# Attention steps moved one place behind the projection segments in an eight-core encoder block

## Chip, cores and metric

One Trainium2 chip, all 8 of its cores, the same program on each. Every core handles 1024 of the 8192 tokens, with a halo on either side. The metric is the device time of one execution in microseconds, taken on the slowest core; a result is the median of several executions.

## The reference, cut to what matters

```python
h = rms_norm(x, attn_norm_w)
q, k, v, gate_b, gate_c, u = split(h @ w_in)        # 1024 | 256 | 256 | 1024 | 1024 | 1024
attn = banded_attention(q, k, v, sinks)             # 8 heads of 128, 2 kv heads, |t-s| <= 128, ALiBi, sink logit
conv = gate_b * dwconv3(gate_c * u, mix_w, mix_b)   # centred depthwise convolution of width 3
x = x + concat(rms_norm(attn), rms_norm(conv)) @ w_out
h = rms_norm(x, ffn_norm_w)
x = x + (silu(dwconv3(h @ w_gate)) * (h @ w_up)) @ w_down
return rms_norm(x, final_norm_w)
```

The attention is computed in blocks of 128 queries, each against 3 key blocks of 128. The softmax has one more term, the sink.

## The kernel before, in words

All activations lie transposed in SBUF, features on the partitions and tokens along the free dimension. There is no scheduler: each engine has its own program, written out in order (`sp_program`, `pool_program`, `pe_program`, `act_program`, `dve_program`), and they meet only through semaphores. An engine takes its instructions strictly in that order, so whatever stands behind a waiting instruction waits too.

The change concerns the stage in which the input projection and the attention run together. The projection is cut into 32 blocks of 128 output features (8 of q, then 8 groups of u, gate_c and gate_b), and each block into 3 **segments** of 342 or 343 tokens: `NSEG` = 96 segments of 16 matmuls (`seg`, L490), into PSUM banks 0 to 3 in turn. VectorE reads each segment out (`seg_out`: L912 for q, L920 for u, L924 for gate_c, L928 for gate_b) and counts `seg_ev`; segment x waits for the read-out of segment x-4.

Between the segments run `NATT` = 72 attention tiles, 9 per head (eight of 128 queries, the ninth of 2). All engines walk the same loop over **steps** x. Step x begins tile n = x - 8 (`AO` = 8) and goes on with older ones:

- TensorE: `scores(n)` (L509, L511, and a mask product L515 for the tiles at the edges of the core's tokens, bank 4 or 5), `turn(n-2)`: three transposes of the probabilities into bank 6 (L525), `mix_values(n-3)`: three products with v into bank 7 (L540), then segment x.
- VectorE: the read-out of segment x-1, `score_min(n)` (L943, the row minimum of the negated scores), `turned_out(n-2)` (L951, the copy out of bank 6), `probabilities(n-1)` (L957 reciprocal, L961 multiply).
- ScalarE: `exp_scores(n)` (L762), `values_out(n-3)` (L770 the scaled copy, L772 the square for the RMSNorm of the attention).

The waits that tie them: `turn` waits for `pn` (L961 of its tile) and `ptc` (the copy of the tile before it); `mix_values` waits for `ptc` of its tile and for `ave`, the `values_out` of the tile before it; `values_out` for `pv_mm`; `exp_scores(n)` for `smin`, the minimum of tile n; `probabilities` for `s_exp`.

From step 24 on the segments belong to the convolution groups, nine steps each (group g has steps 24+9g to 32+9g; the phase is (x-24) mod 9). In phase 6 ScalarE does `middle_tap` (L778) behind its attention work, and VectorE `first_tap` (L965) behind its own. In phase 7 VectorE leaves out the segment's read-out and does `last_tap` (L970) and, in the same function, the scale by the row's RMSNorm factor (L973). In phase 8 it first reads out the two segments left over (L928, which multiply into the convolution's result and so need it scaled). ScalarE squares and copies the finished convolution (`conv_out`, L784, L785): thirds 0 and 1 in phase 8, third 2 in the phase 0 that follows. Six groups (steps 24 to 77) run beside attention tiles in full.

After the last tile TensorE forms the attention's column sums (L546, step 84), ScalarE their inverse root, and VectorE scales the eight attention blocks (`norm_mix`, L977), one per step from step 86. The output projection (`out_mm`, L552) begins behind segment 95 and waits for all eight. The rest (output projection, feed-forward network, final norm) isn't touched.

Of the kernel before, what the change touches and what calls it, by code (L numbers as in the profile page):

```python
# [5 lines left out]
F32 = mybir.dt.float32  # L6
BF16 = mybir.dt.bfloat16
# [42 lines left out]
YCV = CUBUF + 4116  # L50
R1SQ = YCV + 4104
JUNK = R2 + 16452
PBUF = JUNK + 1540
PN = PBUF + 3080
PT = PN + 1536
BIAST = PT + 1536
KMASK = BIAST + 6144
SQC = KMASK + 2816
# [29 lines left out]
NSEG = 3 * len(W_BLOCKS)  # L88
NATT = 72
AO = 8  # L90
# [56 lines left out]
class Mem:  # L147


    def __init__(self, arena, ps):  # L150
        self.arena = arena
        self.ps = ps
        cv = self.view
        self.ident = cv(SM_IDENT, [128], BF16)
        self.ones = cv(SM_ONES, [128], BF16)
        self.par = cv(SM_PAR, [NPAR], F32)
        self.st = cv(SM_ST, [128], F32)
        self.hf = cv(SM_HF, [2], F32)
        self.onesf = cv(SM_ONESF, [128], F32)
        self.epsT = cv(SM_EPS, [1], F32)  # L160
        self.h1T = cv(H1T, [16, EXT], BF16)
        self.qT = cv(QT, [8, NQ], BF16)
        self.kT = cv(KT, [2, 1408], BF16)
        self.vtok = cv(VTOK, [11, 256], BF16)
        self.sq = cv(SQ, [8, NQ], BF16)
        self.rstdbc = cv(RSTDBC, [2, NQ], F32)
        self.r1bc = cv(R1BC, [1284], F32)
        self.kraw = cv(KRAW, [2, EXT], F32)
        self.vraw = cv(VRAW, [11, 256], F32)
        self.xb = [cv(MIXT + 2568 * i, [642], F32) for i in range(NXB)]  # L170
        self.mixT = cv(MIXT, [16, NQ], BF16)
        self.wob = cv(WBUF, [8, 16, 128], BF16)
        self.wkv = cv(WBUF, [16, 512], BF16)
        self.u_sb = cv(UBUF, [1029], F32)
        self.cu = cv(CUBUF, [1029], F32)
        self.ycv = cv(YCV, [1026], F32)
        self.r1sq = cv(R1SQ, [1029], F32)
        self.junk = cv(JUNK, [385], F32)
        self.pf = [cv(PBUF, [385], F32), cv(PBUF + 1540, [385], F32)]
        self.pn = [cv(PN, [384], BF16), cv(PN + 768, [384], BF16)]  # L180
        self.pt = [cv(PT, [3, 128], BF16), cv(PT + 768, [3, 128], BF16)]
        self.biasT = cv(BIAST, [8, 384], BF16)
        self.kmask = cv(KMASK, [1408], BF16)
        self.sqc = cv(SQC, [6, NQ], BF16)
        self.acc1 = cv(ACC1, [1408], F32)
        self.sqx = [cv(SQX + 2568 * i, [642], F32) for i in range(3)]
        self.ln1 = cv(LN1, [1284], F32)
        self.xres = cv(XRES, [16, NQ], F32)
        self.h2T = cv(H2T, [16, NQ], BF16)
        self.sqt = cv(GBUF, [NQ], F32)  # L190
        self.acc = cv(ABUF, [NQ], F32)
        self.r2bc = cv(R2BC, [NQ], F32)
        self.actb = [cv(ACT0, [GRP, 1024], BF16), cv(ACT0 + 22528, [GRP, 1024], BF16)]
        self.gub = cv(GUB, [6, 16, 128], BF16)
        self.wdb = [cv(WDB, [GRP, 512], BF16), cv(WDB + 11264, [GRP, 512], BF16), cv(ACT0, [GRP, 512], BF16),
                    cv(ACT0 + 11264, [GRP, 512], BF16)]
        self.gbuf = cv(GBUF, [NQ], F32)
        self.abuf = cv(ABUF, [1024], F32)
        self.sq3 = [cv(GBUF, [512], F32), cv(GBUF + 2048, [512], F32)]
        self.acc3 = [cv(ABUF, [512], F32), cv(ABUF + 2048, [512], F32)]  # L200
        self.r3bc = [cv(R2BC, [512], F32), cv(R2BC + 2048, [512], F32)]
        self.yt = [None, cv(H2T, [16, 256], F32), cv(H2T + 16384, [16, 128], F32), cv(H2T + 24576, [16, 128], F32)]
# [232 lines left out]
def pe_program(e, m, s):  # L435
# [83 lines left out]
    def turn(n):  # L519
        hq, i, nq = att(n)  # L520
        e.wait_ge(s.pn, n + 1)
        if n >= 1:
            e.wait_ge(s.ptc, n)
        for kb in range(3):
            ins = e.transpose(out=m.psb(6)[:, kb, 0:nq], in_=m.pn[n % 2][0:nq, 128 * kb:128 * kb + 128],  # L525
                              identity=m.ident[0:nq, 0:nq])
        ins.then_inc(s.t_mm, 1)

    def mix_values(n):
        hq, i, nq = att(n)  # L530
        g = hq // 4
        if n == 0:
            e.wait_ge(s.vn, 1)
        e.wait_ge(s.ptc, n + 1)
        if n >= 1:
            e.wait_ge(s.ave, 2 * n)
        for kb in range(3):
            j = i - 1 + kb
            nk = 128 if j < 10 else 2
            ins = e.matmul(ps[:, 7 * 512:7 * 512 + nq], lhsT=m.vtok[0:nk, j, 128 * g:128 * g + 128], rhs=m.pt[n % 2][0:nk, kb, 0:nq],  # L540
                           start=(kb == 0), stop=(kb == 2))
        ins.then_inc(s.pv_mm, 1)
# [17 lines left out]
    for x in range(NSEG):  # L560
        if 0 <= x - AO < NATT:
            scores(x - AO)
        if 0 <= x - AO - 2 < NATT:
            turn(x - AO - 2)
        if 0 <= x - AO - 3 < NATT:
            mix_values(x - AO - 3)
        if x == NATT + AO + 4:
            e.wait_ge(s.ave, 2 * NATT)
            for k in range(3):
                column_sums(0, k, 4 + k)  # L570
        if x == 2:
            x_sums()
        seg(x)
# [141 lines left out]
def act_program(e, m, s):  # L715
# [83 lines left out]
    for x in range(NSEG + 1):  # L799
        if 0 <= x - AO < NATT:  # L800
            exp_scores(x - AO)
        if 0 <= x - AO - 3 < NATT:
            values_out(x - AO - 3)
        if x == NATT + AO + 5:
            e.wait_ge(s.st_mm, 3)
            e.activation(out=m.rstdbc[:, 0, :].rearrange("p (a b) -> p a b", a=3, b=SEG), in_=m.thirds(4, 0, SEG), func=AF.Ln,
                         scale=1.0 / 1024, bias=m.epsT).then_inc(s.st_ln, 1)
            e.wait_ge(s.st_ln, 1)
            e.activation(out=m.rstdbc[:, 0, :], in_=m.rstdbc[:, 0, :], func=AF.Exp, scale=-0.5).then_inc(s.st_ln, 1)
        if x > 24 and (x - 24) % 9 == 0:  # L810
            conv_out((x - 24) // 9 - 1, 2)
        if x >= 24 and (x - 24) % 9 == 6:
            middle_tap((x - 24) // 9)
        if x >= 24 and (x - 24) % 9 == 8:
            conv_out((x - 24) // 9, 0)
            conv_out((x - 24) // 9, 1)
    for k, bk in enumerate((7, 3, 2)):
        e.wait_ge(s.st_mm, 3 + k + 1)
        e.activation(out=m.rstdbc[:, 1, SEG * k:SEG * (k + 1)], in_=ps[:, bk * 512:bk * 512 + SEG], func=AF.Ln,
# [59 lines left out]
def dve_program(e, m, s):  # L879
# [66 lines left out]
    def turned_out(n):  # L946
        hq, i, nq = att(n)
        e.wait_ge(s.t_mm, n + 1)
        if n >= 2:
            e.wait_ge(s.pv_mm, n - 1)  # L950
        e.tensor_copy(out=m.pt[n % 2][:, :, 0:nq], in_=m.psb(6)[:, 0:3, 0:nq]).then_inc(s.ptc, 1)  # L951

    def probabilities(n):
        hq, i, nq = att(n)
        r = st[0:nq, ST_RCP + n % 3:ST_RCP + n % 3 + 1]
        e.wait_ge(s.s_exp, n + 1)
        e.reciprocal(out=r, in_=st[0:nq, ST_DEN + n % 3:ST_DEN + n % 3 + 1]).then_inc(s.rcp, 1)  # L957
        e.wait_ge(s.rcp, n + 1)
        if n >= 2:
            e.wait_ge(s.t_mm, n - 1)  # L960
        e.tensor_scalar_mul(out=m.pn[n % 2][0:nq, :], in0=m.pf[n % 2][0:nq, 0:384], scalar1=r).then_inc(s.pn, 1)  # L961

    def first_tap(g):
        e.wait_ge(s.tap1, g + 1)
# [3 lines left out]
    def last_tap(g):  # L968
        e.wait_ge(s.tap, 3 * g + 1)
        e.scalar_tensor_tensor(out=m.ycv, in0=m.cu[:, 2:1028], scalar=par[:, P_MW2 + g:P_MW2 + g + 1], in1=m.ycv,  # L970
                               op0=ALU.mult, op1=ALU.add).then_inc(s.tap, 1)
        e.wait_ge(s.tap, 3 * g + 2)
        e.tensor_tensor(out=m.ycv, in0=m.ycv, in1=m.r1bc[:, 128:128 + NQ], op=ALU.mult).then_inc(s.tap, 1)  # L973

# [18 lines left out]
    for x in range(NSEG + 1):  # L993
        ph = (x - 24) % 9
        conv = x >= 24
        if x >= 1 and not (conv and ph == 7):
            if conv and ph == 8:
                seg_out(x - 2)
            seg_out(x - 1)
        if x == 4:  # L1000
            for g in range(2):
                e.tensor_tensor(out=m.kT[:, g, 0:EXT], in0=m.kraw[:, g, :], in1=m.r1bc[:, 0:EXT], op=ALU.mult).then_inc(s.kn, 1)
        if 0 <= x - AO < NATT:
            score_min(x - AO)
        if 0 <= x - AO - 2 < NATT:
            turned_out(x - AO - 2)
        if 0 <= x - AO - 1 < NATT:
            probabilities(x - AO - 1)
        if conv and x < NSEG and ph == 6:
            first_tap((x - 24) // 9)  # L1010
        if conv and ph == 7:
            last_tap((x - 24) // 9)
        c = x - (NATT + AO + 6)
        if 0 <= c < 8:
            if c == 0:
                e.wait_ge(s.st_ln, 2)
                e.wait_ge(s.ave, 2 * NATT)
            norm_mix(0, c)
# [169 lines left out]
```

## Time and profile before

| what | value |
|---|---|
| median of 3 executions | 1442.12 us (1439.63 to 1595.69) |
| profiled execution | 1441.3 us |
| span of its slowest core (core 2) | 1440.3 us |
| spans of the 8 cores | 1435.0 to 1440.3 us |
| TensorE busy | 1389.7 us, 96% |
| VectorE busy | 660.2 us, 46% |
| ScalarE busy | 320.6 us, 22% |

The span runs from the first to the last instruction of a core; the execution's time is taken around it. All views below are of core 2. The stretch of the 96 segments starts at 68 and ends at 374 us of the span.

### The profile page before, as it was taken

The page shows a single profiled execution, that of the slowest core. Times are in us where ns is not written, and L with a number is a line of the kernel's source. Part 1 is how long each engine was busy: PE and PEld are TensorE (multiplying, and loading weights), DVE is VectorE, ACT ScalarE, POOL GpSimd, SP SyncE. Part 2 cuts the span into 40 slices and gives each one's busy share as a digit, 9 for nine tenths or more (in the row PEclk, how much of TensorE's full clock was granted, in tenths as well). Part 3 has the DMA queues.
Part 4 walks back from the last instruction along what each step waited for, and adds up shares of the span by engine and source line. Part 5 has one row for each costly group of instructions (what it writes and reads, how often), then busy time and mean ns, then how long its engine had stood idle before and what let it go on. Part 6 is the DMA issues. An engine that isn't in the chain of part 4 may idle for free.

```text
span 1440.3 us, 22082 instructions; the slowest of 8 cores (1435.0 to 1440.3 us)
## 1 busy us (share of the span) xinstructions
PE 1389.7 (96%) x8602; PEld 806.5 (56%) x8602; DVE 660.2 (46%) x1015; ACT 320.6 (22%) x586; POOL 121.8 (8%) x195
## 2 busy tenths in 40 slices
PE   5999999999999999999999999999999999999995
PEld 3566666666666655554455555445555445555475
DVE  3645666665633254443234444224444323444356
ACT  4533344433233221110001111001111000111232
POOL 1100000000001000000000000000000000100233
PEclk8999999999999999999999999999999999999998
DMA  9963323323676274442426444236444333950024
GB/s 225 213 108 56 58 47 58 56 49 60 185 185 113 41 121 79 75 74 45 81 55 124 78 73 74 50 72 104 79 77 73 63 70 66 170 94 16 0 77 159
DMA packets 34502, 126.16 MB, mean 88 GB/s; under 512 B 3936, under 2 KB 4064, under 8 KB 32352
## 3 DMA queue, kind: packets, MB, share of 16 engines
q0 software_dynamic: 23360, 97.30, 39.7%
q1 hardware_dynamic: 11040, 27.44, 5.6%
q8 instruction: 71, 1.16, 0.3%
q14 instruction: 31, 0.25, 0.1%
HBM read 213.63 MB, written 8.39 MB: 154 GB/s over the span
## 4 chain that ended last, share of the span: by engine, by line
PE 88%; DVE 5%; issue 2%; DMA 2%; ACT 1%; POOL 0%; SPq 0%; DVEq 0%; ACTq 0%; POOLq 0%
PE ps L616 22%; PE ps L636 21%; PE ps L656 16%; PE ps L490 13%; PE ps L552 8%; PE ps L691 3%; DMA arena<-xA 2%; DVE arena L1072 1%; PE ps L463 1%; PE ps L454 1%; PE ps L525 1%; PE ps L540 1%; PE ps L509 1%; PE ps L511 1%; DVE arena L970 1%
## 5 line engine op out<-in xcount | busy, mean ns | idle before, releaser
L616 PE MATMUL ps<-arena 128*128 128x342 bf16 x2112 | 317.4, 308 | 0.0
L636 PE MATMUL ps<-arena 128*128 128x512 bf16 x1408 | 315.5, 380 | 0.0
L616 PEld LDWEIGHTS ps<-arena 128*128 128x128 bf16 x2112 | 206.0, 98 | 110.3
L490 PE MATMUL ps<-arena 128*128 128x342 bf16 (+1 forms) x1536 | 239.9, 311 | 0.9 <-ACT arena L735 0.9
L636 PEld LDWEIGHTS ps<-arena 128*128 128x128 bf16 x1408 | 137.9, 98 | 164.5 <-issue 0.2
L656 PE MATMUL ps<-arena 128*128 128x512 bf16 x1056 | 228.4, 379 | 0.0
L846 ACT ACTIVATE arena<-arena 128x1024 f32<-128x1024 f32 x44 | 54.7, 1242 | 607.0 <-DVE arena L1044 607.0
L490 PEld LDWEIGHTS ps<-arena 128*128 128x128 bf16 x1536 | 146.8, 98 | 70.9 <-issue 1.1
L656 PEld LDWEIGHTS ps<-arena 128*128 128x128 bf16 x1056 | 103.3, 98 | 124.6
L1044 DVE TENSOR_TENSOR arena<-ps,arena 128x1026 f32<-128x1026 f32 x44 | 54.0, 1228 | 207.9 <-PE ps L616 207.8
L1067 DVE TENSOR_TENSOR arena<-ps,arena 128x512 f32<-128x512 f32 x96 | 66.5, 693 | 156.7 <-PE ps L656 156.5
L552 PE MATMUL ps<-arena 128*128 128x342 bf16 x768 | 113.9, 308 | 1.5 <-DVE arena L1028 1.0
L552 PEld LDWEIGHTS ps<-arena 128*128 128x128 bf16 x768 | 74.3, 97 | 40.8 <-issue 3.5
L1047 DVE SCALAR_TENSOR_TENSOR arena<-arena 128x1024 f32<-128x1024 f32 x44 | 56.6, 1286 | 63.7 <-ACT arena L846 63.7
L1053 DVE TENSOR_TENSOR arena<-arena 128x1024 f32<-128x1024 f32 x44 | 54.0, 1227 | 56.8 <-ACT arena L849 56.8
L691 PE MATMUL ps<-arena 128*128 128x128 bf16 (+2 forms) x704 | 77.7, 272 | 0.3 <-DVE arena L1058 0.3
L762 ACT ACTIVATE arena<-ps,arena 128x385 f32<-128x385 f32 (+1 forms) x72 | 41.9, 581 | 147.8 <-DVE arena L943 147.8
L849 ACT ACTIVATE arena<-arena 128x1024 f32<-128x1024 f32 x44 | 46.6, 1059 | 123.9 <-DVE arena L1050 123.9
L691 PEld LDWEIGHTS ps<-arena 128*128 128x128 bf16 x704 | 54.3, 98 | 24.3 <-issue 1.4
L1050 DVE SCALAR_TENSOR_TENSOR arena<-arena 128x1024 f32<-128x1024 f32 x44 | 56.6, 1285 | 4.6
L1058 DVE TENSOR_TENSOR arena<-ps,arena 128x1024 bf16<-128x1024 f32 x44 | 53.9, 1225 | 7.7 <-DVE arena L1053 7.7
L382 POOL DMA_DIRECT2D arena<-w_gate x44 | 23.4, 532 | 320.2 <-PE ps L616 320.2
(98 smaller groups left out, 919.8 us busy)
## 6 DMA issues: line engine op xcount, KB each, us to landing
arena<-w_gate POOLq DMA_DIRECT2D x44, 512.0 KB, 5.1
arena<-w_up POOLq DMA_DIRECT2D x44, 512.0 KB, 5.2
arena<-w_down POOLq DMA_DIRECT2D x16, 1408.0 KB, 11.5
arena<-w_in POOLq DMA_DIRECT2D x32, 512.0 KB, 5.3
arena<-xT SPq DMA_DIRECT2D x16, 513.0 KB, 17.9
arena<-w_out POOLq DMA_DIRECT2D x16, 512.0 KB, 5.8
arena<-xB SPq DMA_DIRECT2D x16, 321.0 KB, 11.4
arena<-xA SPq DMA_DIRECT2D x16, 320.0 KB, 19.7
```

Of the source, the lines that this page charges most:

```text
L490: ins = e.matmul(ps[:, bk * 512:bk * 512 + n], lhsT=m.wob[:, (b + 4) % 8, kc, :], rhs=m.h1T[:, kc, c0:c0 + n], start=(kc == 0), stop=(kc = ...
L552: return e.matmul(ps[:, bk * 512:bk * 512 + SEG], lhsT=m.wob[:, (36 + dc) % 8, kc, :], rhs=m.mixT[:, kc, k * SEG:(k + 1) * SEG], start=(kc ...
L616: ins = e.matmul(ps[:, (GATE_BANK + k) * 512:(GATE_BANK + k) * 512 + SEG], lhsT=m.gub[:, sl, kc, :], rhs=m.h2T[:, kc, SEG * k:SEG * (k + 1 ...
L636: ins = e.matmul(ps[:, off:off + w], lhsT=m.gub[:, sl, kc, :], rhs=m.h2T[:, kc, cc:cc + w], start=(kc == 0), stop=(kc == 15))
L656: ins = e.matmul(ps[:, bk * 512:(bk + 1) * 512], lhsT=m.wdb[k % 2][:, kc, f0:f0 + 128], rhs=m.actb[ab][:, kc, half * 512:(half + 1) * 512] ...
L691: ins = e.matmul(ps[:, bk * 512 + q * nt:bk * 512 + (q + 1) * nt], lhsT=m.wdb[b][:, kc, f0:f0 + 128], rhs=m.actb[ab][:, kc, t0:t0 + nt], s ...
L846: e.activation(out=m.abuf, in_=m.gbuf[:, 1:1025], func=AF.Identity, scale=par[:, P_FW1 + c:P_FW1 + c + 1], bias=par[:, P_FB + c:P_FB + c + ...
L1044: e.tensor_tensor(out=g.rearrange("p (a b) -> p a b", a=3, b=SEG), in0=m.thirds(GATE_BANK, 0, SEG), in1=m.r2bc.rearrange("p (a b) -> p a b ...
L1047: e.scalar_tensor_tensor(out=a, in0=g[:, 0:1024], scalar=par[:, P_FW0 + c:P_FW0 + c + 1], in1=a, op0=ALU.mult, op1=ALU.add).then_inc(s.f2, 1)
L1050: e.scalar_tensor_tensor(out=a, in0=g[:, 2:1026], scalar=par[:, P_FW2 + c:P_FW2 + c + 1], in1=a, op0=ALU.mult, op1=ALU.add).then_inc(s.f2, 1)
L1053: e.tensor_tensor(out=a, in0=a, in1=m.r2bc[:, 1:1025], op=ALU.mult).then_inc(s.f2, 1)
L1067: e.tensor_tensor(out=xr, in0=ps[:, bk * 512:(bk + 1) * 512], in1=xr, op=ALU.add).then_inc(s.dn_add, 1)
```

## The change

Transposes and value products of a tile move one step further behind its scores (three and four steps instead of two and three), on TensorE, and with them the copy of the transposed tile on VectorE and `values_out` on ScalarE. `probabilities` stays one step behind. The probabilities get a third buffer; its 768 bytes come from `junk`, the scratch output of the minimum, which becomes bf16. In the convolution groups the row scale and the read-out of the first two gate_b segments move from their places at the end of phase 7 and the start of phase 8 to the end of phase 8, behind the attention work; `conv_out` of thirds 0 and 1 moves to phase 0, that of third 2 to phase 1. Column sums and `norm_mix` come one step later.

```diff
-PBUF = JUNK + 1540
+PBUF = JUNK + 772
 PN = PBUF + 3080
-PT = PN + 1536
+PT = PN + 2304
...
-        self.junk = cv(JUNK, [385], F32)
+        self.junk = cv(JUNK, [385], BF16)
...
-        self.pn = [cv(PN, [384], BF16), cv(PN + 768, [384], BF16)]
+        self.pn = [cv(PN + 768 * i, [384], BF16) for i in range(3)]
...
-            ins = e.transpose(out=m.psb(6)[:, kb, 0:nq], in_=m.pn[n % 2][0:nq, 128 * kb:128 * kb + 128],
+            ins = e.transpose(out=m.psb(6)[:, kb, 0:nq], in_=m.pn[n % 3][0:nq, 128 * kb:128 * kb + 128],
...
             scores(x - AO)
-        if 0 <= x - AO - 2 < NATT:
-            turn(x - AO - 2)
         if 0 <= x - AO - 3 < NATT:
-            mix_values(x - AO - 3)
-        if x == NATT + AO + 4:
+            turn(x - AO - 3)
+        if 0 <= x - AO - 4 < NATT:
+            mix_values(x - AO - 4)
+        if x == NATT + AO + 5:
             e.wait_ge(s.ave, 2 * NATT)
...
             exp_scores(x - AO)
-        if 0 <= x - AO - 3 < NATT:
-            values_out(x - AO - 3)
-        if x == NATT + AO + 5:
+        if 0 <= x - AO - 4 < NATT:
+            values_out(x - AO - 4)
+        if x == NATT + AO + 6:
...
         if x > 24 and (x - 24) % 9 == 0:
+            conv_out((x - 24) // 9 - 1, 0)
+            conv_out((x - 24) // 9 - 1, 1)
+        if x > 25 and (x - 24) % 9 == 1 or x == NSEG:
             conv_out((x - 24) // 9 - 1, 2)
         if x >= 24 and (x - 24) % 9 == 6:
             middle_tap((x - 24) // 9)
-        if x >= 24 and (x - 24) % 9 == 8:
-            conv_out((x - 24) // 9, 0)
-            conv_out((x - 24) // 9, 1)
...
-        if n >= 2:
-            e.wait_ge(s.t_mm, n - 1)
-        e.tensor_scalar_mul(out=m.pn[n % 2][0:nq, :], in0=m.pf[n % 2][0:nq, 0:384], scalar1=r).then_inc(s.pn, 1)
+        if n >= 3:
+            e.wait_ge(s.t_mm, n - 2)
+        e.tensor_scalar_mul(out=m.pn[n % 3][0:nq, :], in0=m.pf[n % 2][0:nq, 0:384], scalar1=r).then_inc(s.pn, 1)
...
                                op0=ALU.mult, op1=ALU.add).then_inc(s.tap, 1)
+
+    def row_scale(g):
         e.wait_ge(s.tap, 3 * g + 2)
         e.tensor_tensor(out=m.ycv, in0=m.ycv, in1=m.r1bc[:, 128:128 + NQ], op=ALU.mult).then_inc(s.tap, 1)
...
-        if x >= 1 and not (conv and ph == 7):
-            if conv and ph == 8:
-                seg_out(x - 2)
+        if x >= 1 and not (conv and ph >= 7):
             seg_out(x - 1)
...
             score_min(x - AO)
-        if 0 <= x - AO - 2 < NATT:
-            turned_out(x - AO - 2)
+        if 0 <= x - AO - 3 < NATT:
+            turned_out(x - AO - 3)
         if 0 <= x - AO - 1 < NATT:
             probabilities(x - AO - 1)
         if conv and x < NSEG and ph == 6:
             first_tap((x - 24) // 9)
         if conv and ph == 7:
             last_tap((x - 24) // 9)
-        c = x - (NATT + AO + 6)
+        if conv and ph == 8:
+            row_scale((x - 24) // 9)
+            seg_out(x - 2)
+            seg_out(x - 1)
+        c = x - (NATT + AO + 7)
         if 0 <= c < 8:
```

## Rows read from the trace of the kernel before

**Rows 1.** The page, busy us of each engine (share of the span) xinstructions.
```profile
PE 1389.7 (96%) x8602; PEld 806.5 (56%) x8602; DVE 660.2 (46%) x1015; ACT 320.6 (22%) x586; POOL 121.8 (8%) x195
```

**Rows 2.** TensorE's waits, 90 to 330 us: waited for, us in total, times, longest.
```profile
PE ps L525 <- DVE arena L961: 11.7, 12, 1.7
```

**Rows 3.** Timeline of TensorE, segments 13 to 15: start us, us, what.
```profile
107.95 2.49 PE L490 MATMUL ps<-arena 128*128 128x342 bf16 x16
...
110.93 2.49 PE L490 MATMUL ps<-arena 128*128 128x342 bf16 x16
...
114.18 2.49 PE L490 MATMUL ps<-arena 128*128 128x342 bf16 x16
```

**Rows 4.** Timeline of TensorE, segments 67 to 70, with [idle before <-releaser].
```profile
287.22 2.49 PE L490 MATMUL ps<-arena 128*128 128x342 bf16 x16
...
290.34 0.33 PE L525 MATMUL ps<-arena 128*128 128x128 bf16 x3 [0.31 <-DVE arena L961]
290.57 0.33 PE L540 MATMUL ps<-arena 128*128 128x128 bf16 x3
290.73 2.49 PE L490 MATMUL ps<-arena 128*128 128x342 bf16 x16
...
295.31 0.33 PE L525 MATMUL ps<-arena 128*128 128x128 bf16 x3 [1.61 <-DVE arena L961]
...
295.78 2.51 PE L490 MATMUL ps<-arena 128*128 128x343 bf16 x16
...
299.12 1.04 PE L490 MATMUL ps<-arena 128*128 128x343 bf16 x6
```

**Rows 5.** Timeline of VectorE, steps 66 to 68.
```profile
287.38 1.29 DVE L965 SCALAR_TENSOR_TENSOR arena<-arena 128x1026 f32<-128x1026 f32 x1 [1.46 <-ACT arena L778]
288.58 0.55 DVE L943 TENSOR_SCALAR_CACHE_REDUCE arena<-ps 128x385 f32<-128x385 f32 x1
...
289.06 0.35 DVE L951 COPY arena<-ps 128x384 bf16<-128x384 bf16 x1
...
289.66 0.42 DVE L961 TENSOR_SCALAR arena<-arena 128x384 bf16<-128x384 f32 x1 [0.18 <-DVE arena L957]
289.99 1.28 DVE L970 SCALAR_TENSOR_TENSOR arena<-arena 128x1026 f32<-128x1026 f32 x1
291.38 1.23 DVE L973 TENSOR_TENSOR arena<-arena 128x1026 f32<-128x1026 f32 x1
292.71 0.94 DVE L928 TENSOR_TENSOR arena<-ps,arena 128x342 f32<-128x342 f32 x2
...
294.64 0.42 DVE L961 TENSOR_SCALAR arena<-arena 128x384 bf16<-128x384 f32 x1 [0.18 <-DVE arena L957]
```

**Rows 6.** Timeline of ScalarE, steps 67 to 69.
```profile
289.29 0.58 ACT L762 ACTIVATE arena<-ps,arena 128x385 f32<-128x385 f32 x1 [2.02 <-DVE arena L943]
...
290.12 0.28 ACT L772 ACTIVATE arena<-ps 128x128 bf16<-128x128 f32 x1
...
295.25 0.49 ACT L784 ACTIVATE arena<-arena 128x342 bf16<-128x342 f32 x1
...
296.95 0.58 ACT L762 ACTIVATE arena<-ps,arena 128x385 f32<-128x385 f32 x1
```

**Rows 7.** Segment 42: TensorE's timeline; then a window, PEclk ahead of DMA share.
```profile
202.98 4.17 PE L490 MATMUL ps<-arena 128*128 128x343 bf16 x16
...
203.00:208.00 5.00, 5.00 (x28) 2.61 (x27) 1.40 (x7) 3.00 (x9) 0.00 (x0) 0.66 0.45 90
```

**Rows 8.** Groups of VectorE by form: xcount | busy us, mean ns | idle before.
```profile
L912 DVE SCALAR_TENSOR_TENSOR arena<-ps,arena 128x342 bf16<-128x342 f32 x24 | 12.2, 514 | 34.3 <-PE ps L490 22.8 <-ACT arena L745 11.5
L928 DVE TENSOR_TENSOR arena<-ps,arena 128x342 f32<-128x342 f32 x24 | 11.6, 510 | 2.9 <-PE ps L490 2.1
```

**Rows 9.** Timelines of VectorE and TensorE at the end of the stretch.
```profile
370.18 1.22 DVE L977 TENSOR_TENSOR arena<-arena 128x1026 bf16<-128x1026 bf16 x1
...
373.66 3.65 PE L552 MATMUL ps<-arena 128*128 128x342 bf16 x24
```

## Prediction

> **What bounds the kernel now.** I read the page first. TensorE is busy for 1389.7 us, 96% of the span [rows 1], so only time in which it stands still, or runs at a lower granted clock, can be won. The diff touches the stretch of the 96 input-projection segments. The second view is TensorE's waits there: one line stands out, the transposes (L525) waiting for the normalised probabilities (L961), 12 times, 1.7 us at the longest [rows 2]. The third view is TensorE in order of time. In a head block without convolution one step takes 110.93 - 107.95 = 2.98 us, and one with the mask product of an eighth block takes 114.18 - 110.93 = 3.25 us [rows 3]. The conv group of steps 60 to 68 shows the 12 waits as two per group, in six groups. Segment 68 starts 290.73 - 287.22 = 3.51 us behind segment 67, where 2.98 would do: 0.53 us lost. Segment 69 starts 295.78 - 290.73 = 5.05 us behind, where 3.25 would do: 1.80 us lost [rows 3, 4]. So a group loses 2.33 us and six lose 14.0 us. The idle entries (0.31 and 1.61 us) are smaller than what the starts lose; I go by the starts. 14.0 us is the most that the move can give in waits, 1.0% of the span.
>
> **Why the waits are there.** VectorE's row of the same group tells it [rows 5]. The first tap (L965, 287.38) comes after ScalarE's middle tap and holds the queue for 1.20 us; the minimum of tile 59 starts behind it at 288.58, the probabilities of tile 58 at 289.66, ending at 290.08, and the transposes go at 290.34. Then the last tap (L970), the row scale (L973) and two segments (L928) follow in a run, so that tile 59's probabilities start only at 294.64. They end at 295.06, and TensorE goes at 295.31.
>
> **Transposes one step later.** No instruction is added or removed on TensorE. In step 68 it will turn tile 57 and in step 69 tile 58, whose probabilities are ready one step ahead (tile 58's at 290.08), before TensorE wants them. The third probability buffer lets VectorE run that far ahead. This alone removes the wait of L525, both times.
>
> But the value product moves too, and it keeps its tie: in step x it waits for the values_out (L770, L772) that ScalarE does in step x-1. That stands in ScalarE's queue behind exp_scores of the newest tile, which waits for that tile's minimum. This chain is not loosened, since only the tile number in it changes. In step 67 it is: first tap, minimum at 288.58, exp at 289.29, square of the values 290.12 to 290.40 [rows 5, 6]. TensorE streamed the value product of step 68 at 290.57, 0.17 behind the end of that square, and was then held by its transposes as much as by it; alone it may take 0.14 to 0.17. So it streams at 290.54 to 290.57 again [rows 4]. Segment 68 starts 0.16 later, at about 290.70 instead of 290.73. **The first wait stays almost whole**: 0.50 of 0.53 us. It is merely entered at L540 instead of L525.
>
> **Row scale and two segments one step later.** Same instructions, another order on VectorE. After L970 at 289.99 now comes the minimum of tile 60, at the spacing seen behind the first tap (288.58 - 287.38 = 1.20): 291.19. From there at the spacings of [rows 5]: the turned tile's copy 0.48 on, 291.67; probabilities 1.08 on, 292.27; row scale 0.33 behind them, 292.60; segment 66 at 293.93 (1.33, as 292.71 - 291.38); 67 at 294.36 and 68 at 294.79 (two take 0.94 and one 0.51 [rows 5, 8], so 0.43 apart); the minimum of tile 61 at 295.22; the copy of tile 58 from 295.70 to 296.05. ScalarE's exp follows the minimum by 0.71, and its squares end 1.11 behind the start of exp [rows 5, 6]: values are out at 293.01 in step 68 and at 297.04 in step 69.
>
> TensorE without waits: segment 69 at 290.70 + 3.25 = 293.95, so its value product is due at 293.8 and its values are out at 293.01: free. Segment 70 follows 299.12 - 295.78 = 3.34 later [rows 4], at 297.29; its value product is due 0.16 ahead at 297.13 and can stream at 297.04 plus 0.14 to 0.17, at 297.2. **The second wait shrinks from 1.80 to about 0.07 us.** The transposes of that step need the copy of 296.05 and are due at 296.9: free.
>
> Per group 2.33 - 0.57 = 1.76 us, six times: **10.6 us**.
>
> What else hangs on the late places. Segment 70 reuses segment 66's bank, read out by 293.93 + 0.51 = 294.44 and wanted at 297.3: 2.8 us of cover; beyond it each us late costs a us. The convolution outputs (L784, L785) move on ScalarE from step 68 to step 69 (two segments' four) and from step 69 to 70 (two). The four now take 296.95 - 295.25 = 1.70 us [rows 6]; behind the squares of 297.04 they hold exp of tile 62 until about 298.7, whose values are out at 299.8 and due at 297.3 + 3.25 - 0.16 = 300.4: 0.6 us of cover. The middle tap waits for the outputs of the group before, which end four steps ahead of it: free. No DMA changes its place, nor anything on the queues of GpSimd and SyncE; weight loads are released by segments and move along with them. The column sums of the attention part only change places with a segment: nothing.
>
> **The buffer's price: a bf16 scratch output.** No row shows the minimum (0.55 us, 385 columns from PSUM) writing bf16. The nearest are reads of PSUM of 342 columns, 514 ns writing bf16 (L912) and 510 ns writing f32 (L928) [rows 8]: no difference. Bounds: 0.02 us dearer each, or as cheap as the 384-column multiply from SBUF, 0.42 us (L961) [rows 5], 0.13 us less. Cheaper by 0.13 would advance both chains and give 6 x (0.13 + 0.07) = 1.2 us more; dearer by 0.02 costs 6 x 0.04 = 0.2 us. I take zero, by the rows from PSUM. The Trainium skill (VectorE: DVE Perf Modes, What auto-detection actually checks) says that the doubled rates want all tensors 16-bit, or one source and the destination both in SBUF. A float32 source in PSUM meets neither, so by that rule the sum would stay as it is, where by L961's row it would gain the 1.2 us.
>
> **The end of the stretch.** The eight scalings of the attention part (L977) start one step later, so the eighth falls behind the last tap of the last group. The scaling at 370.18 (1.22 us) [rows 9] becomes the seventh. An operation starts 0.09 ahead of the end of the one before it (289.66 + 0.42 - 289.99): last tap 371.31, eighth scaling 371.31 + 1.20 = 372.51, end 373.73. The output projection waits for it. It begins at 373.66 now [rows 9] and, 0.26 behind as with L525 and L961, would at about 374.0: **0.4 us lost** with rounding up, once.
>
> **The clock.** Right behind one of the six long waits the mean granted clock was 0.66 over 203 to 208 us, part of it at the 1.2 GHz level and the rest at 2.4, and the 16 products of segment 42 took 4.17 us instead of 2.51 [rows 4, 7]: 1.66 us. TensorE had stood for 1.7 us just before [rows 2]. So I count this dip as gone: **1.7 us**. If it is chance and stays, the sum is 10.2 instead of 11.9. The Trainium skill (TensorE: Matmul & The Clock Gate, What's actually happening) has the clock halved by idleness and released by activity, which points the same way.
>
> **The sum**: 10.6 + 1.7 - 0.4 = 11.9 us. The profiled execution took 1441.3 us around its span of 1440.3, and the median of the runs is 1442.12, 0.8 above. 1441.3 - 11.9 = 1429.4; 1442.1 - 11.9 = 1430.2. I say 1430.
>
> **Rivals.**
> - *Both waits go*: the values chain is not entered at 290.5, because a cheaper minimum or a quicker hand-over moves it. Then 14.0 + 1.7 - 0.4 = 15.3: 1427. Against it: from the first tap to the squares the chain is the same in both orders. Chance 0.06.
> - *The value product takes over part of the second wait too*: VectorE's run in steps 68 and 69 (row scale, three segments, minimum) ends 1 us later than its spacings say. Then 6 us of the 11.9 go: 1436. Chance 0.09.
> - *The move does nothing*: the second chain is 1.7 us late and every group keeps its length: 1442, or 1440 without the dip. For it: the chain is the same kind as the first, which does stay. Against: 1.7 us is more than the whole read-out of segments in it. Chance 0.04.
> - *Slower*: the waits become twelve short ones on L540 and the clock drops behind them as it did behind segment 41. One drop costs 1.66 us; more than 11.9 / 1.66 = 7 of them in the slowest core turn the sign, and all twelve give 12 x 1.66 - 11.9 = 8 us slower: 1450. Against it: one of twelve waits had a drop behind it, and a long one. Chance 0.02.
> - The forecast keeps 0.79.
>
> **Range.** The forecast's own bounds: 1430.2 less 1.2 (cheap minimum) and less 0.8 (the profiled execution is that much under the median) = 1428; plus 1.7 (the dip stays) and 0.2 = 1432. With the neighbours on either side I give 1426.5 to 1436. About 2%, 29 us, is what a measurement of this kernel can tell from no change; the waits here don't add up to that. Faster by more 0.01, within 0.97, slower by more 0.02.
>
> **What the changed profile must show.** TensorE's waits: L525 on L961 gone; some six entries of the value product (L540) behind ScalarE's L772; segments 67 to 68 about 3.48 us apart, 68 to 69 about 3.25, 69 to 70 about 3.4. VectorE: L943 at 0.55 us, and in the last step of a group ahead of L973. No clock dip behind segment 41. A wait of some 0.3 us of the output projection for L977. I am wrong if segment 68 follows 67 in 2.98 us (the values chain was not the limit), or if segment 70 is over 0.5 us late (VectorE's run is longer than its spacings say).

## The result, and the profile after

The changed kernel takes 1430.99 and 1431.9 us; the kernel before took 1439.63, 1441.74 and 1442.12 us beside it. The ratio is 0.9932, 95% interval 0.9916 to 0.9948: 9.8 us faster, 0.7% of the whole. (The plain medians, 1513.49 and 1441.93 us, hold executions in which one die ran at a lower clock; they are left out here and below.) Forecast were 1430 us and a range of 1426.5 to 1436. The profiled execution took 1431.9 us around a span of 1430.9.

TensorE in order of time, segments 67 to 70 of the changed kernel; it answers to [rows 4]. All views of it are of core 2, the slowest here too.

```profile
278.97 2.48 PE L490 MATMUL ps<-arena 128*128 128x342 bf16 x16
...
281.61 0.33 PE L525 MATMUL ps<-arena 128*128 128x128 bf16 x3
282.28 0.33 PE L540 MATMUL ps<-arena 128*128 128x128 bf16 x3 [0.34 <-ACT arena L772]
282.44 2.49 PE L490 MATMUL ps<-arena 128*128 128x342 bf16 x16
...
285.69 2.51 PE L490 MATMUL ps<-arena 128*128 128x343 bf16 x16
...
289.06 1.18 PE L490 MATMUL ps<-arena 128*128 128x343 bf16 x7
```

The transposes of step 68 (L525, 281.61) now follow the scores without a pause. The value product behind them waits for ScalarE until 282.28. Segment 68 starts 3.47 us behind segment 67, as late as before for all practical purposes (3.51), and segment 69 only 3.25 us behind (5.05). Segment 70 follows in 3.37 us (3.34 before).

VectorE of the same stretch, answering to [rows 5].

```profile
279.12 1.29 DVE L965 SCALAR_TENSOR_TENSOR arena<-arena 128x1026 f32<-128x1026 f32 x1 [1.54 <-ACT arena L778]
280.33 0.55 DVE L943 TENSOR_SCALAR_CACHE_REDUCE arena<-ps 128x385 bf16<-128x385 f32 x1
...
281.74 1.28 DVE L970 SCALAR_TENSOR_TENSOR arena<-arena 128x1026 f32<-128x1026 f32 x1
282.94 0.56 DVE L943 TENSOR_SCALAR_CACHE_REDUCE arena<-ps 128x385 bf16<-128x385 f32 x1
...
284.35 1.22 DVE L975 TENSOR_TENSOR arena<-arena 128x1026 f32<-128x1026 f32 x1
285.68 1.35 DVE L928 TENSOR_TENSOR arena<-ps,arena 128x342 f32<-128x342 f32 x3
286.95 0.55 DVE L943 TENSOR_SCALAR_CACHE_REDUCE arena<-ps 128x385 bf16<-128x385 f32 x1
```

Counted from the last tap (L970), the minimum comes 1.20 us on, the row scale (now L975) 2.61, the first gate_b segment 3.94 and the next minimum 5.21. The forecast had 1.20, 2.61, 3.94 and 5.23. The minimum takes 0.55 us whether its scratch output is f32 or bf16.

ScalarE between them: exp of step 67 and the squares of the value product's tile.

```profile
281.04 0.58 ACT L762 ACTIVATE arena<-ps,arena 128x385 f32<-128x385 f32 x1 [2.02 <-DVE arena L943]
...
281.86 0.27 ACT L772 ACTIVATE arena<-ps 128x128 bf16<-128x128 f32 x1
```

TensorE in the waits view, whole span (us in total, times, longest).

```profile
PE ps L540 <- ACT arena L772: 2.3, 6, 0.6
```

The line L525 <- L961 of [rows 2] is gone. Six waits of L540 stand in its place, one per group. The chain reads backwards from 282.28: squares of the values end at 282.13, behind exp at 281.04, behind the minimum at 280.33, behind the first tap at 279.12.

Not every group is like this one. In the group before (segments 58 to 60), segment 61 comes 3.57 us behind segment 60 where the other groups have 3.35 to 3.37, and in the one before that segment 50 comes 3.76 us behind segment 49 instead of 3.48. Both stand so on all eight cores, within 0.05 us.

The end of the stretch, VectorE and TensorE, answering to [rows 9].

```profile
361.17 1.22 DVE L979 TENSOR_TENSOR arena<-arena 128x1026 bf16<-128x1026 bf16 x1
...
362.64 3.65 PE L552 MATMUL ps<-arena 128*128 128x342 bf16 x24 [0.16 <-issue]
```

The eighth scaling (now L979) ends at 362.39 and the output projection begins 0.25 us later. On all cores its first product starts 0.46 to 0.50 us behind the start of the last product of segment 95, against 0.14 to 0.15 before: 0.32 to 0.36 us lost.

One thing was not foreseen, and no wait shows it. TensorE at segments 17 to 19, at the end of the first head, where no convolution runs. The kernel before:

```profile
120.75 2.49 PE L490 MATMUL ps<-arena 128*128 128x342 bf16 x16
...
123.85 2.49 PE L490 MATMUL ps<-arena 128*128 128x342 bf16 x16
...
126.89 2.50 PE L490 MATMUL ps<-arena 128*128 128x342 bf16 x16
```

The changed kernel:

```profile
120.08 2.49 PE L490 MATMUL ps<-arena 128*128 128x342 bf16 x16
...
123.28 2.49 PE L490 MATMUL ps<-arena 128*128 128x342 bf16 x16
...
126.35 2.49 PE L490 MATMUL ps<-arena 128*128 128x342 bf16 x16
```

Before, the transposes of the 2-query tile fell into the step that also has a mask product, and the step took 123.85 - 120.75 = 3.10 us, the next 3.04. Now it takes 3.20 us, and the 2-query tile is one step on, in a step of 3.07. With the two steps behind it, each head costs 0.19 us more, the same in each of the seven heads that end inside the stretch: 1.3 us.

Last, two windows of the changed kernel (the granted clock ahead of the DMA share). The projection and attention:

```profile
80.00:362.00 282.00, 279.70 (x2121) 184.13 (x2120) 178.24 (x502) 111.27 (x352) 16.35 (x31) 1.00 0.36 61
```

A place in the last stage:

```profile
1394.00:1400.00 6.00, 4.82 (x44) 4.30 (x45) 2.67 (x3) 2.01 (x4) 2.02 (x2) 0.72 0.52 196
```

The clock stayed at its upper level through this window, where [rows 7] had shown the dip. But the slowest core of this execution met one at 1394 us, where the kernel before had none on its slowest core.

### The profile page after: what moved, and what is told of

Same layout as the page of the kernel before. It is cut to its first block, busy times and chain, and to the rows that moved or that the text cites. A ratio compares the mean times of both kernels' runs of the same rounds, so it can differ in the third digit from the quotient of the medians.

```text
span 1430.9 us, 22012 instructions; the slowest of 8 cores (1427.5 to 1430.9 us)
## 1 busy us (share of the span) xinstructions
PE 1384.1 (97%) x8533; PEld 806.6 (56%) x8602; DVE 658.9 (46%) x1015; ACT 319.6 (22%) x586; POOL 121.5 (8%) x195
## 4 chain that ended last, share of the span: by engine, by line
PE 90%; DVE 3%; issue 2%; ACT 2%; DMA 2%; POOL 0%; SPq 0%; DVEq 0%; ACTq 0%; POOLq 0%
PE ps L616 22%; PE ps L636 21%; PE ps L656 16%; PE ps L490 14%; PE ps L552 8%; PE ps L691 3%; DMA arena<-xA 2%; DVE arena L1076 1%; PE ps L463 1%; PE ps L454 1%; PE ps L525 1%; PE ps L540 1%; PE ps L509 1%; PE ps L511 1%; PE ps L546 0%
## 5 line engine op out<-in xcount | busy, mean ns | idle before, releaser
L636 PE MATMUL ps<-arena 128*128 128x512 bf16 x1364 | 306.0, 381 | 2.4
L656 PE MATMUL ps<-arena 128*128 128x512 bf16 x1035 | 227.3, 379 | 1.1
## 6 DMA issues: line engine op xcount, KB each, us to landing
arena<-xB SPq DMA_DIRECT2D x16, 321.0 KB, 10.7
```

The source lines that it names most:

```text
L636: ins = e.matmul(ps[:, off:off + w], lhsT=m.gub[:, sl, kc, :], rhs=m.h2T[:, kc, cc:cc + w], start=(kc == 0), stop=(kc == 15))
L656: ins = e.matmul(ps[:, bk * 512:(bk + 1) * 512], lhsT=m.wdb[k % 2][:, kc, f0:f0 + 128], rhs=m.actb[ab][:, kc, half * 512:(half + 1) * 512] ...
```

## The experiments

Kernel N below is the kernel of experiment N. Each was timed in three rounds (the last in five) beside the kernel before on the same chip; "ratio" is to that kernel.

**1. The first half alone.** As the changed kernel, but row scale, read-outs and convolution outputs in their old places (some of the lines, against the changed kernel):

```diff
+        if x >= 24 and (x - 24) % 9 == 8:
+            conv_out((x - 24) // 9, 0)
+            conv_out((x - 24) // 9, 1)
...
-    def row_scale(g):
...
+            if conv and ph == 8:
+                seg_out(x - 2)
             seg_out(x - 1)
```

> Only the first half of the change: transposes and value products one step later, third buffer, bf16 scratch; row scale, read-outs and convolution outputs stay where they were. My theory (the value product is tied to the values_out of the step before, which VectorE's run delays): the waits only move from L525 to L540. Segment 67 to 68 some 3.48 us, 68 to 69 some 4.95 to 5.05; whole time no better than before, about 1442 to 1443 (it keeps the 0.19 us per head and the 0.3 us at the output projection that the changed kernel shows). Rival (the pn wait was the limit, its removal brought the gain): 68 to 69 near 3.25 us and about 1431.

Measured: ratio 1.0021 (1.0010 to 1.0032), 3 us slower than before. TensorE of segments 68 and 69:

```profile
292.37 2.49 PE L490 MATMUL ps<-arena 128*128 128x342 bf16 x16
...
296.21 0.33 PE L525 MATMUL ps<-arena 128*128 128x128 bf16 x3 [0.87 <-DVE arena L951]
297.19 0.33 PE L540 MATMUL ps<-arena 128*128 128x128 bf16 x3 [0.65 <-ACT arena L772]
297.57 2.51 PE L490 MATMUL ps<-arena 128*128 128x343 bf16 x16
```

Its waits from 85 to 335 us (us in total, times, longest):

```profile
PE ps L540 <- ACT arena L772: 6.2, 12, 0.7
PE ps L525 <- DVE arena L951: 4.9, 6, 0.9
```

No transpose waits for probabilities any more, and nothing is won. The long wait has split in two: the transposes wait for the copy of bank 6 (L951), the value product for the squares (L772). Both hang on VectorE's unchanged run. Segment 69 comes 5.20 us behind segment 68 here; over the six groups and eight cores this step takes 4.65 to 5.32 us (the steps ahead of it were expected at 3.48 and came at 3.47 to 3.88). That the copy would be late as well I had not said. Expected was a loss of 1 us at most, and it is 3. Some of that is the clock, which fell behind the long wait in seven of the 48 groups (three before), at 1.6 to 1.7 us each. In the mean of the eight cores the segments take 2.2 us longer than before: 1.3 for the 2-query tiles and 0.8 for the four dips more. What else the time has lies outside the segments and stays open. One of the dips, on this kernel's slowest core, window 203 to 208 us:

```profile
203.00:208.00 5.00, 4.35 (x21) 2.26 (x19) 1.91 (x7) 4.09 (x14) 0.00 (x0) 0.66 0.60 105
```

**2. The second half alone.** The kernel before with (some of the lines)

```diff
+    def row_scale(g):
...
+        if conv and ph == 8:
+            row_scale((x - 24) // 9)
+            seg_out(x - 2)
+            seg_out(x - 1)
```

and the convolution outputs one step on.

> Only the second half: the row scale and two read-outs behind the attention work of phase 8, convolution outputs one step on; transposes stay two steps behind, two buffers, f32 scratch. My theory: tile 59's probabilities then come before the row scale, so the long wait goes (68 to 69 near 3.25 us, from 5.05), the short one stays (67 to 68 3.51 us, on L525), no cost per head and none at the output projection: about 1430, 1 to 2 us better than the full change. Rival (both halves are needed): the long wait stays in part, 1436 to 1442.

Measured: ratio 0.9926 (0.9898 to 0.9955), three executions at 1431.84 to 1432.00 us. TensorE of segments 67 to 70:

```profile
281.25 2.49 PE L490 MATMUL ps<-arena 128*128 128x342 bf16 x16
...
284.35 0.33 PE L525 MATMUL ps<-arena 128*128 128x128 bf16 x3 [0.29 <-DVE arena L961]
...
284.75 2.49 PE L490 MATMUL ps<-arena 128*128 128x342 bf16 x16
...
288.00 2.51 PE L490 MATMUL ps<-arena 128*128 128x343 bf16 x16
...
291.46 0.75 PE L490 MATMUL ps<-arena 128*128 128x343 bf16 x4
```

This half alone gives the whole gain of the change: the long wait is gone (3.25 us), the short one stays on the probabilities (3.50), with two buffers and the transposes where they were. Segment 70 comes 0.09 us later behind segment 69 than with the full change (3.46 us against 3.37). In the group of segment 42 the same step takes 3.72 to 3.76 us, since its transposes wait 0.26 us for late probabilities. In time it cannot be told from the full change; the 1 to 2 us that were expected on top don't show. In the steps it is 1.0 us shorter, and the output projection keeps its 0.3. (Here and below "the 96 segments" run from the start of the first to the start of the last, each step taken as the median of eight cores: 291.2 us here and 292.1 there.)

**3. values_out ahead of exp.** The changed kernel with the two calls swapped in ScalarE's loop:

```diff
+        if 0 <= x - AO - 4 < NATT:
+            values_out(x - AO - 4)
         if 0 <= x - AO < NATT:
             exp_scores(x - AO)
-        if 0 <= x - AO - 4 < NATT:
-            values_out(x - AO - 4)
```

> The changed kernel with one swap on ScalarE: values_out ahead of exp_scores in every step, so that the value product's wait no longer hangs on the newest tile's minimum. My theory: the six waits of L540 go, 67 to 68 falls from 3.48 to 2.98 us, 6 x 0.5 = 3 us less: about 1428.5. Rival (the minimum behind the first tap delays TensorE in another way, through the copy of bank 6 or through exp): 67 to 68 stays near 3.5 and the time at 1431, or exp becomes late by the values' 0.5 us in all 72 steps and the time rises.

Measured: ratio 0.9906 (0.9882 to 0.9930), median 1428.93 us. TensorE of segments 67 and 68 (core 3, the slowest here):

```profile
280.15 2.48 PE L490 MATMUL ps<-arena 128*128 128x342 bf16 x16
...
283.13 2.49 PE L490 MATMUL ps<-arena 128*128 128x342 bf16 x16
```

ScalarE of step 67:

```profile
280.68 0.27 ACT L772 ACTIVATE arena<-ps 128x128 bf16<-128x128 f32 x1
281.80 0.58 ACT L762 ACTIVATE arena<-ps,arena 128x385 f32<-128x385 f32 x1 [0.85 <-DVE arena L943]
```

The squares are done 0.85 us before exp can start, the step takes 2.98 us, and the waits view of the stretch is empty. So the short wait did hang on the place of values_out behind exp, as the prediction had it.

**4. Transposes over 128 rows.** The changed kernel with

```diff
-            ins = e.transpose(out=m.psb(6)[:, kb, 0:nq], in_=m.pn[n % 3][0:nq, 128 * kb:128 * kb + 128],
-                              identity=m.ident[0:nq, 0:nq])
+            ins = e.transpose(out=m.psb(6)[:, kb, :], in_=m.pn[n % 3][:, 128 * kb:128 * kb + 128],
+                              identity=m.ident)
```

> The changed kernel with the transposes of the 2-query tiles done over all 128 rows (the extra columns are never read). Tests where the 0.19 us per head come from that the change adds in phases 2 to 5. Theory (a weight load of 2 rows between loads of 128 rows isn't pulled ahead, and before the change it stood beside the mask product, whose load has 1 row, and shared its gap): the step from phase 3 to 4 falls from 3.10 to 3.00 us, 8 heads, 0.8 us in all. Rival (the gap comes from the place of the tile in the order, not from its rows): 3.10 stays.

Measured: ratio 0.9934 (0.9909 to 0.9959); 0.8 us is under what the times can show. The steps show it. First TensorE's weight loads (PEld) in the kernel before. The load of the mask product has 1 row, those of the 2-query tile's transposes 2 rows, and they stand side by side behind one gap:

```profile
123.08 0.10 PEld L511 LDWEIGHTS ps<-arena 128*128 128x128 bf16 x1
123.49 0.09 PEld L515 LDWEIGHTS ps<-arena 1*128 1x128 bf16 x1 [0.32 <-issue]
123.50 0.15 PEld L525 LDWEIGHTS ps<-arena 2*128 2x128 bf16 x3
```

In the changed kernel the mask product's load keeps its gap, and the transposes, one step on, have their own:

```profile
122.82 0.09 PEld L515 LDWEIGHTS ps<-arena 1*128 1x128 bf16 x1 [0.32 <-issue]
...
125.60 0.10 PEld L511 LDWEIGHTS ps<-arena 128*128 128x128 bf16 x1
126.02 0.14 PEld L525 LDWEIGHTS ps<-arena 2*128 2x128 bf16 x3 [0.32 <-issue]
```

The transposes' loads in this one:

```profile
127.02 0.10 PEld L511 LDWEIGHTS ps<-arena 128*128 128x128 bf16 x1
127.18 0.31 PEld L525 LDWEIGHTS ps<-arena 128*128 128x128 bf16 x3
```

A load of 2 rows starts 0.42 us behind the load ahead of it, one of 128 rows 0.16 us. The step falls from 3.10 to 3.01 us in every head (3.08 to 2.98 among the q segments), though it now does more work. That is 0.10 of the 0.19 us per head. The other 0.09 is still there: the mask product's gap, which the 2-row loads no longer share. (The padding lengthens what the transposes stream as well, from 2 columns to 128, so rows and columns were changed together; in experiments 6 and 7 the mask product of the eighth and first blocks changes in its rows alone.)

**5. Row scale late, middle tap early.** Kernel 2 with

```diff
+        if x >= 24 and (x - 24) % 9 == 6:
+            middle_tap((x - 24) // 9)
         if 0 <= x - AO < NATT:
             exp_scores(x - AO)
...
-        if x >= 24 and (x - 24) % 9 == 6:
-            middle_tap((x - 24) // 9)
```

> The second half of the change alone (row scale late, transposes two steps behind as before the change) with ScalarE's middle tap moved ahead of exp_scores in phase 6, where ScalarE sits idle. My theory: the short wait of every group begins with the first tap, which waits for the middle tap and holds the next minimum back by 1.5 us; with the middle tap earlier both ties (pn and values_out) are met in time and 67 to 68 falls from 3.51 to 2.98 us, 68 to 69 stays 3.25, 69 to 70 at 3.35. No cost per head: about 1.5 us better than the changed kernel with values_out first (1428.9), so 1427. Rival (exp of the tile in phase 6, late by the tap's 0.5 us, becomes the new wait): 66 to 67 grows over 3.1 us and the time stays at 1429 to 1432.

Measured: ratio 0.9895 (0.9869 to 0.9921), three executions at 1426.04 to 1427.74 us. ScalarE's middle tap in step 66, with exp behind it at 275.35:

```profile
274.20 1.24 ACT L778 ACTIVATE arena<-arena 128x1026 f32<-128x1026 f32 x1 [1.37 <-DVE arena L924]
```

TensorE of segments 67 to 69:

```profile
276.91 2.49 PE L490 MATMUL ps<-arena 128*128 128x342 bf16 x16
...
279.89 2.49 PE L490 MATMUL ps<-arena 128*128 128x342 bf16 x16
...
283.14 2.51 PE L490 MATMUL ps<-arena 128*128 128x343 bf16 x16
```

Both waits are gone (2.98 and 3.25 us), exp of step 66 is late without harm, and no head pays for a moved tile. The short wait began in ScalarE's order of work: the middle tap stood behind the attention work, where it could have stood ahead.

**6 and 7. The small weight loads over 128 rows.** Kernel 5, the transposes of kernel 4, and the scores' bias and mask products over all partitions, with the other rows of the mask table zero (one value product per head keeps a load of 2 rows); some of the lines:

```diff
-        ins = e.matmul(ps[0:nq, bk * 512:bk * 512 + 384], lhsT=m.ident[0:nq, 0:nq], rhs=m.biasT[0:nq, hq, :],
+        ins = e.matmul(ps[0:nq, bk * 512:bk * 512 + 384], lhsT=m.ident[:, 0:nq], rhs=m.biasT[:, hq, :],
...
-            ins = e.matmul(ps[0:nq, bk * 512 + o:bk * 512 + o + w], lhsT=m.ones[0:1, 0:nq], rhs=m.kmask[0:1, k0 + o:k0 + o + w],
+            ins = e.matmul(ps[0:nq, bk * 512 + o:bk * 512 + o + w], lhsT=m.ones[:, 0:nq], rhs=m.kmask[:, k0 + o:k0 + o + w],
```

> The same kernel, and every weight load of the scores' mask and bias products and of the transposes over 128 rows (the mask table's other rows are zero), so that no load of 1 or 2 rows stands between loads of 128. Theory of the gaps at a change of the row count: the masked steps fall from 3.25, 3.33, 3.25 and 3.10 to about 3.04 to 3.05 us each, some 0.76 us per head, 6 us in all: about 1421. Rival (the masked steps are long for the mask's own time): they fall by under 0.05 us each and the time stays at 1427.

> The kernel of row scale late, middle tap early and 128-row weight loads once more, in more rounds, for an interval. Its profiled execution took 1423.2 us. By the step times it should stand 14 + 5.6 = 19.6 us under the kernel before, less whatever the clock dips at either end give or take (1.7 us each): a ratio of 0.986 to 0.988. Rival (part of the 5.6 us of the masked steps is given back later, since the earlier run of 1423.2 stood only 3.2 us under its sister): 0.989.

Measured: the first time 1423.16 and 1423.18 us, some 4 us under kernel 5 where 6 were expected; the second time five executions at 1421.06 to 1423.39 (median 1421.72), ratio 0.985 (0.980 to 0.990), an interval too wide to tell the expected 0.986 to 0.988 from its rival's 0.989. TensorE of segments 14 to 17 in the second run, whose steps hold an eighth, a ninth and a first block; [rows 3] show the step of the eighth block before:

```profile
111.00 2.49 PE L491 MATMUL ps<-arena 128*128 128x342 bf16 x16
...
114.04 2.49 PE L491 MATMUL ps<-arena 128*128 128x342 bf16 x16
...
117.28 2.49 PE L491 MATMUL ps<-arena 128*128 128x342 bf16 x16
...
120.31 1.18 PE L491 MATMUL ps<-arena 128*128 128x342 bf16 x7
```

The masked steps took 3.25, 3.33, 3.25 and 3.10 us and take 3.04, 3.24, 3.04 and 3.01 now, 0.60 us per head without convolution, where 0.76 were expected; the 96 segments take 281.7 us in one run and 282.6 in the other, against 287.3 in kernel 5. The ninth block's step keeps most of its length. The row counts are equal now, but its scores load only 2 columns of weights, and the gaps stand where the number of columns changes, down and up again:

```profile
116.45 0.08 PEld L510 LDWEIGHTS ps<-arena 128*2 128x2 bf16 x1 [0.28 <-issue]
...
116.93 0.17 PEld L526 LDWEIGHTS ps<-arena 128*128 128x128 bf16 x3 [0.23 <-issue]
```

No run changes the columns alone, so that they are the cause is not shown. This is the fastest kernel of the study, some 20 us under the kernel before and 10 under the change.

## Why the prediction was right, and where not

The sum by its terms, on core 2, which was the slowest of both executions:

| term | forecast | measured |
|---|---|---|
| two waits in six groups | -10.6 | -10.7 |
| clock dip behind segment 41 | -1.7 | -1.7 |
| output projection waits for L979 | +0.4 | +0.3 |
| 2-query tile in a step of its own, 7 heads | 0 | +1.3 |
| start of the segments, a dip near segment 2, 8th head | 0 | -0.3 |
| clock dip at 1394 us | 0 | +1.7 |
| span | -11.9 | -9.4 |

**The bound and the place of the waits** held: kernel 5 with both waits gone shows 301.3 - 287.3 = 14.0 us in the medians of the 96 segments (the dips behind the long waits are not in these medians). That the sum over six groups came out within 0.1 us is partly luck. The forecast took one group six times. On core 2 the six lost 14.2 us before instead of 14.0, and 3.6 after instead of 3.4, since two groups kept 0.2 to 0.3 us more than the one that was worked out.

**The tie of the value product** held. The wait for probabilities went and the one for the squares took its place: 3.48 us was forecast from segment 67 to 68, 3.47 came. At segment 49 exp starts 0.99 us behind the start of the minimum instead of 0.71, and the step is longer by as much (3.76). Kernel 3 cuts that tie alone and the wait is gone; kernel 5 brings the tie's start forward and it is gone too.

**VectorE's new order** held within 0.02 us at every operation shown, and with it the end of the long wait: 3.41 us was forecast from segment 69 to 70 and 3.37 came. In the group of segment 60 it was 3.57. But kernels 1 and 2 show that I gave the two halves wrong weights. I wrote that the later transposes alone remove the pn wait both times, which is so, and priced the halves together. The half that the change is named after brings nothing alone; it loses 3 us. The other half brings everything alone, since with the row scale behind the attention work the probabilities are no longer late, for transposes at the old distance as well. The numbers for this stood in the prediction (tile 59's probabilities at 292.27 instead of 294.64); I did not ask of each half what it would do by itself.

**The step that failed** is the sentence that no instruction is added or removed on TensorE, taken as a price of nothing for the moved products. The instructions are the same, but their neighbours are not: 1.3 us. It and the 1.7 us of the dip at 1394 are what the span of the profiled execution has over the forecast (2.5 us), less 0.5 us of small terms. The forecast time of 1430 is 1.5 us under the measured 1431.5, the mean of 1430.99 and 1431.9; how much of that the dip has in them is not known. Before the change the 2-query tile's transposes (2 rows) stood next to the mask product (1 row), and the two shared one gap in the weight loads. Apart, each has its own. Kernel 4 pads the transposes to 128 rows and their gap is gone (0.10 of the 0.19 us per head); kernels 6 and 7 pad the mask product's rows too, and its gap is gone as well (3.10 to 3.01 us in the step that both shared).

**The clock** behind the long wait was taken rightly as its companion: over all the kernels, from segment 24 to the last it fell only behind the long wait, in 3 of the 48 groups of the kernel before and 7 of 48 of kernel 1, and in no kernel without that wait. (Ahead of these groups, near segment 2, most cores of every kernel show a dip.) Most long waits had none, 45 of 48 and 41 of 48. The slowest core of the profiled execution had one, so the term held there; for five of its eight cores it would have been nothing. The forecast's slower rival, drops behind short waits, never came. That the slowest core then met a dip in the last stage is not explained; the changed kernel shows such dips on four of its cores near 1394 us, the kernel before on one, near 1404. Kernel 1 has none; kernels 2 to 6 have one on three to seven of their cores, kernel 7 on one. Whether it is chance or the shifted time of the last stage stays open.

**The scratch output** in bf16 costs and gives nothing: 558 ns on average against 556. By the Trainium skill (VectorE: DVE Perf Modes, What auto-detection actually checks) a float32 source in PSUM meets neither condition for a doubled rate, and this trace agrees.

## What to carry to other kernels

When a wait is taken away by moving a consumer later, list every other semaphore that the moved work waits for and follow each back to the same late engine; then price each half of the change by itself, as one of them may do it all. In a hand-ordered queue look first at what could simply stand the other way round: here two moves into idle ScalarE and VectorE time (kernel 5) were worth all 14 us. And a product of 1 or 2 rows behind products of 128 cost more here than one of 128; try to pad it with zero rows, or to put two such side by side.

## What the runs showed of the hardware

A weight load of 1 or 2 rows behind the 128-row load of the bias product (L511, 384 columns) is not overlapped as the others are: it starts 0.41 to 0.42 us behind the load before it instead of 0.16, in every such place of the kernel before and the changed kernel. The way back shows no such gap: in the changed kernel a load of 128 rows starts 0.10 to 0.16 us behind the mask product's load of 1 row, where both load 128 columns. Padding the mask product from 1 row to 128, 128 times the data, made its step 0.2 us shorter. The Trainium skill (TensorE: Matmul & The Clock Gate, Step-by-step: what each phase is for) says that loads are pulled ahead of running products where the row groups don't conflict or the load goes to the background buffer. The loads of 128 rows behind others of 128 behave so; those of 1 and 2 rows do not, and here the measurement decides.

In the step of segment 49 ScalarE's exp started 0.28 us later behind the minimum than in the other groups, on all eight cores, with the changed kernel as with kernel 4 (3.76 us from segment 49 to 50 against 3.48). It is always at the same place, its cause is open, and it is too small to show in a time.
